# High-weight products first where low weights are late, q and k factors kept in PSUM, another split of the last output weights

### What does this kernel compute?

```python
def _swiglu(x, wi, wo):
    a, b = jnp.split(x @ wi, 2, axis=-1)
    return (jax.nn.silu(a) * b) @ wo
# _diff_attention: 8 heads, two maps each, head size 64
    q = _rms_norm(q.reshape(bsz, t, A_HEADS, 2, A_HD), qk_norm[0])
    k = _rms_norm(k.reshape(bsz, t, A_HEADS, 2, A_HD), qk_norm[1])
...
        logits = jnp.einsum("bqhmd,bkhmd->bmhqk", qb, k).astype(jnp.float32) * scale + bias
...
# around every mixer
    h = h + mix @ w_out[layer]
```

### What was edited?

Where a feed-forward follows an output projection (four of six), TensorE starts its first two chunks when the high weights are there: in the first half of a chunk it issues all high-weight products of the tiles, waits for the low weights, and issues the low-weight products. The second tile of the third output chunk is done likewise. In the differential mixer the factors of q and k are computed in place in PSUM instead of into an SBUF tile. Of the last mixer's second output chunk, GpSimd splits the first tile (VectorE before) and VectorE the second, after the last head's maxima (GpSimd before).

```diff
@@ first_tiles
-            return {..., "wo2": 11 + c, "wo3": 14}[stage.name]
+            return {..., "wo2": 10 + c, "wo3": 13}[stage.name]
@@ SyncE, out_projection: the chunk's loads
+                    if n == 2 and c == 3:
+                        sp.wait_ge(wo2_tile, 1)
@@ GpSimd
             g = st["wo2"].first + 1
-            gp.wait_ge(rest_ready, g)
-            split(g, n, 3 * n // 2)
-            gp.wait_ge(tile_rest, first_tiles(st["wo2"], 1))
-            split(g, 3 * n // 2, 2 * n).then_inc(rest_ready, 1)
+            gp.wait_ge(tile_head, 5)
+            gp.tensor_tensor(w_lo[g % 2][:, 0:n], raw[g % 2][:, 0:n], w_hi[g % 2][:, 0:n].bitcast(F32), ALU.subtract).then_inc(wo2_tile, 1)
@@ ScalarE, diff_mixer (qk_norms = bank[:, 6:8, 0:TOK], in PSUM)
-                        settle(act.activation(aln[:, :, :], bank[:, 6:8, 0:TOK], ACT.Ln, ...))
-                        act.activation(aln[:, :, :], aln[:, :, :], ACT.Exp, scale=-0.5).then_inc(a_rms, 1)
+                        settle(act.activation(qk_norms, qk_norms, ACT.Ln, ...))
+                        act.activation(qk_norms, qk_norms, ACT.Exp, scale=-0.5).then_inc(a_rms, 1)
@@ VectorE, diff_mixer
-                                                         in1=aln[:, m, :], op0=ALU.mult, op1=ALU.mult)
+                                                         in1=qk_norms[:, m, :], op0=ALU.mult, op1=ALU.mult)
...
-                        else:
-                            g, t = stage.first + h + 2, slice(0, KT * P)
-                            v.wait_ge(tile_head, 5)
-                            v.tensor_tensor(w_lo[g % 2][:, t], raw[g % 2][:, t], w_hi[g % 2][:, t].bitcast(F32), ALU.subtract).then_inc(tile_rest, 1)
                         v.wait_ge(a_logits, h + 1)
...
                         ins.then_inc(a_max, 1)
+                        if h == 7:
+                            g, t = st["wo2"].first + 1, slice(KT * P, 2 * KT * P)
+                            v.wait_ge(head_ready, g + 1)
+                            v.tensor_tensor(w_lo[g % 2][:, t], raw[g % 2][:, t], w_hi[g % 2][:, t].bitcast(F32), ALU.subtract).then_inc(rest_ready, 1)
@@ TensorE
+            def heads_first(to, slot, at, moving, cols, order, before, lows_ready, start=True, stop=True):
+                hi, lo = moving
+                for i, k in enumerate(order):
+                    if before:
+                        before(i, k)
+                    w = w_hi[slot][:, at + k * P:at + (k + 1) * P]
+                    mm(to, lhsT=w, rhs=hi[:, k, cols], start=start and i == 0, stop=False)
+                    mm(to, lhsT=w, rhs=lo[:, k, cols], start=False, stop=False)
+                lows_ready()
+                for i, k in enumerate(order):
+                    ins = mm(to, lhsT=w_lo[slot][:, at + k * P:at + (k + 1) * P], rhs=hi[:, k, cols], start=False,
+                             stop=stop and i == len(order) - 1)
+                return ins
@@ early
-                if p == 4 or (n, p) == (2, 2):
+                if (n, p) == (2, 2):
+                    pe.wait_ge(wo2_tile, 1)
+                elif p == 4:
@@ out_projection
+                        elif i == 2:
+                            pe.wait_ge(head_ready, g + 1)
+                            cols = outs[n][2]
+                            ins = heads_first(bank[:, out_banks[n][2 * i + q], 0:width(cols)], g % 2, q * KT * P, (y_hi, y_lo), cols, order, None,
+                                              lambda: pe.wait_ge(rest_ready, g + 1))
+                            continue
@@ feed_forward
+                late = f.prep not in (6, 9)
                 def up(c, s, before=None, between=None):
-                    pe.wait_ge(rest_ready, ups.first + c + 1)
+                    def lows_ready():
+                        pe.wait_ge(rest_ready, ups.first + c + 1)
+                    heads = late and isinstance(c, int) and c < 2
+                    if heads:
+                        pe.wait_ge(head_ready, ups.first + c + 1)
+                    else:
+                        lows_ready()
                     pe.wait_ge(drained, ups.first + c - 1)
                     pieces = [range(KT)] if before is None else [range(KT - 2), range(KT - 2, KT)]
                     for tiles in pieces:
                         for q in range(2):
-                            ins = product(bank[:, 2 * s + q, 0:n], ..., start=0 in tiles, stop=KT - 1 in tiles)
+                            at = (bank[:, 2 * s + q, 0:n], ...)
+                            flags = {"start": 0 in tiles, "stop": KT - 1 in tiles}
+                            ins = heads_first(*at, lows_ready, **flags) if heads and q == 0 and 0 in tiles else product(*at, **flags)
```

More of the change, by code:

```diff
@@ L162, in two_blocks @@
             aqkv = sb("aqkv", [P, 2, 3, TOK], F32, ph)
-            asq, aln, avn = sb("asq", [P, 2, TOK], F32, ph), sb("aln", [P, 2, TOK], F32, ph), sb("avn", [P, 3, P], F32, ph)
+            asq, avn = sb("asq", [P, 2, TOK], F32, ph), sb("avn", [P, 3, P], F32, ph)
             al, apd = sb("al", [P, 2, LOG], F32, ph), sb("apd", [P, LOG], F32, ph)
@@ L207, in two_blocks @@
         tile_head, tile_rest = sem("tile_head"), sem("tile_rest")
-        stick_head = sem("stick_head")
+        stick_head, wo2_tile = sem("stick_head"), sem("wo2_tile")
         weights_used, drained = sem("weights_used"), sem("drained")
@@ L290, in two_blocks @@
         soft_tail = bank[:, 4:6, 0:384]
+        qk_norms = bank[:, 6:8, 0:TOK]
         def input_tile(n):
@@ L343, in first_tiles @@
         def first_tiles(stage, c):
-            return {"mem0": c + 1, "wo0": 3, "wo1": 4, "up2": 5, "diff": 5 + c - 1, "wo2": 11 + c, "wo3": 14}[stage.name]
+            return {"mem0": c + 1, "wo0": 3, "wo1": 4, "up2": 5, "diff": 5 + c - 1, "wo2": 10 + c, "wo3": 13}[stage.name]
         def mixer_order(stage, u):
@@ L853, in diff_mixer @@
                         act.wait_ge(a_sums, h + 1)
-                        settle(act.activation(aln[:, :, :], bank[:, 6:8, 0:TOK], ACT.Ln, bias=eps[:, 0:1], scale=1.0 / HD))
-                        act.activation(aln[:, :, :], aln[:, :, :], ACT.Exp, scale=-0.5).then_inc(a_rms, 1)
+                        settle(act.activation(qk_norms, qk_norms, ACT.Ln, bias=eps[:, 0:1], scale=1.0 / HD))
+                        act.activation(qk_norms, qk_norms, ACT.Exp, scale=-0.5).then_inc(a_rms, 1)
                     if b > 0:
@@ L2096, in up @@
                         for q in range(2):
-                            ins = product(bank[:, 2 * s + q, 0:n], (ups.first + s) % 2, q * KT * P, xg, f.cols, tiles,
-                                          before if q == 0 else None, start=0 in tiles, stop=KT - 1 in tiles)
+                            at = (bank[:, 2 * s + q, 0:n], (ups.first + s) % 2, q * KT * P, xg, f.cols, tiles, before if q == 0 else None)
+                            flags = {"start": 0 in tiles, "stop": KT - 1 in tiles}
+                            ins = heads_first(*at, lows_ready, **flags) if heads and q == 0 and 0 in tiles else product(*at, **flags)
                             if between and q == 0:
@@ L2106, in feed_forward @@
                     up(1, 1)
-                elif f.prep == 9:
+                elif not late:
                     up(0, 0, operand(f.prep))
```

### What does the profiler show before the change?

How to read it: one execution, slowest core, us unless ns; L and a number is a source line. 1 busy time by engine, 2 the same in 40 slices (tenths; PEclk the granted TensorE clock), 3 DMA queues, 4 the chain that set the end, 5 groups by cost and what they waited for, 6 DMA issues and landing times.

```text
span 1703.3 us, 34375 instructions
## 1 busy us (share of the span) xinstructions
PE 1672.1 (98%) x13441; PEld 1630.8 (96%) x13441; DVE 956.5 (56%) x1188; ACT 835.8 (49%) x1161; POOL 736.2 (43%) x489
## 2 busy tenths in 40 slices
PE   7999999999999999999999899999999999999999
PEld 6999999999999999999999899999999988899999
DVE  6685555633655556545466745555555567665553
ACT  5444454455544544443466544444444446654442
POOL 6235553354555545553332355533554324245520
PEclk9999999999999999999999999999999999999999
DMA  7658876643887756676643466665667741356673
GB/s 204 174 162 228 233 200 189 166 118 94 217 223 200 205 148 173 173 200 171 176 108 89 111 183 174 189 183 148 173 173 190 184 108 51 100 149 191 179 209 112
DMA packets 538562, 283.55 MB, mean 166 GB/s; under 512 B 12112, under 2 KB 532817, under 8 KB 538481
## 3 DMA queue, kind: packets, MB, share of 16 engines
q1 hardware_dynamic: 538065, 281.30, 60.6%
q0 software_dynamic: 352, 1.09, 0.3%
q10 hardware_dynamic: 64, 0.02, 0.0%
HBM read 281.29 MB, written 5.53 MB: 168 GB/s over the span
## 4 chain that ended last, share of the span: by engine, by line
PE 79%; DVE 7%; ACT 7%; DMA 3%; SPq 1%; issue 1%; POOL 1%; POOLq 0%; ACTq 0%; DVEq 0%
PE bank L1599 24%; PE bank L1601 24%; PE bank L1600 24%; ACT w_hi L702 3%; DVE w_lo L1112 3%; PE bank L1969 2%; ACT al L885 1%; PE bank L1625 1%; DMA raw<-in_w_down 1%; SPq L380 1%; PE bank L1932 1%; DMA raw<-in_ffn_wi 1%; DVE xg_lo L1123 1%; DVE aqkv L1316 1%; DMA raw<-in_a_in 1%
## 5 line engine op out<-in xcount | busy, mean ns | idle before, releaser
L1599 PE MATMUL bank<-xg_hi,w_hi 128*128 128x272 f32 (+1 forms) x2576 | 740.7, 288 | 7.5 <-DVE w_lo L1112 7.5
L1601 PE MATMUL bank<-xg_hi,w_lo 128*128 128x272 f32 (+1 forms) x2576 | 734.6, 285 | 0.0
L1600 PE MATMUL bank<-xg_lo,w_hi 128*128 128x272 f32 (+1 forms) x2576 | 732.8, 284 | 0.0
L1112 DVE TENSOR_TENSOR w_lo<-raw,w_hi 128x2048 fp32r<-128x2048 f32 (+3 forms) x200 | 501.1, 2505 | 260.5 <-ACT w_hi L702 260.2
L702 ACT ACTIVATE w_hi<-raw 128x2048 fp32r<-128x2048 f32 (+3 forms) x212 | 442.0, 2085 | 266.1 <-PE bank L1601 252.7
L1599 PEld LDWEIGHTS bank<-xg_hi,w_hi 128*128 128x128 f32 x2576 | 485.7, 189 | 11.7 <-DVE w_lo L1112 8.5
L1601 PEld LDWEIGHTS bank<-xg_hi,w_lo 128*128 128x128 f32 x2576 | 486.0, 189 | 0.0
L1600 PEld LDWEIGHTS bank<-xg_lo,w_hi 128*128 128x128 f32 x2576 | 484.8, 188 | 0.7
L585 POOL TENSOR_TENSOR up<-gate,up 128x256 f32<-128x256 f32 (+1 forms) x132 | 304.2, 2305 | 257.6 <-ACT gate L1038 257.5
L1599 PE MATMUL bank<-act_hi,w_hi 128*128 128x256 f32 (+1 forms) x1056 | 300.9, 285 | 0.2
L1600 PE MATMUL bank<-act_lo,w_hi 128*128 128x256 f32 (+1 forms) x1056 | 300.7, 285 | 0.0
(11 more groups left out here) (294 smaller groups left out, 1843.8 us busy)
## 6 DMA issues: line engine op xcount, KB each, us to landing
raw<-in_ffn_wi SPq DMA_DIRECT2D x176, 512.0 KB, 4.9
raw<-in_ffn_wo SPq DMA_DIRECT2D x32, 1408.0 KB, 7.2
raw<-in_w_gate SPq DMA_DIRECT2D x44, 512.0 KB, 4.1
raw<-in_w_up SPq DMA_DIRECT2D x44, 512.0 KB, 5.3
raw<-in_w_down SPq DMA_DIRECT2D x16, 1408.0 KB, 7.1
raw<-in_a_w_in SPq DMA_DIRECT2D x24, 512.0 KB, 5.4
raw<-in_a_in SPq DMA_DIRECT2D x20, 512.0 KB, 6.4
raw<-in_w_o SPq DMA_DIRECT2D x16, 512.0 KB, 4.9
```

The costliest lines, as they stand in the source:

```text
L1112: v.tensor_tensor(w_lo[slot][:, 0:n], raw[slot][:, 0:n], w_hi[slot][:, 0:n].bitcast(F32), ALU.subtract).then_inc(rest_ready, 1)
L1599: mm(to, lhsT=w_hi[slot][:, w], rhs=hi[:, k, cols], start=start and i == 0, stop=False)
L1600: mm(to, lhsT=w_hi[slot][:, w], rhs=lo[:, k, cols], start=False, stop=False)
L1601: ins = mm(to, lhsT=w_lo[slot][:, w], rhs=hi[:, k, cols], start=False, stop=stop and i == len(order) - 1)
```

### How long did it take before?

| what | value |
|---|---|
| median of 3 runs | 1703.96 us |
| the profiled execution, its own time | 1705.07 us |
| span of its profile | 1703.3 us |
| TensorE matmul busy | 1672.1 us (98%) |
| VectorE / ScalarE / GpSimd busy | 956.5 / 835.8 / 736.2 us |
| mean granted TensorE clock | 0.997 |
| 1022 to 1064 us: TensorE busy, matmuls | 42.00 us, 335 |
| 937 to 979 us (end of the differential mixer): TensorE busy | 36.55 of 42 us |
| 426 to 468 us (start of a feed-forward): TensorE busy | 40.42 of 42 us |

### What was expected?

TensorE was taken to bound the kernel, so only idle time could be won: 6.8 + 0.6 + 1.5 + 0.9 = 9.8 us, less about 1 us, from 1703.96 to 1695.1 us, 8 in 10 between 1692.3 and 1699.5.

### Did it help?

Run time stayed within half a per cent, down by 0.43%.

The changed kernel takes 1696.90 us (median of 5 runs, 1695.19 to 1698.50) against 1703.96 us before, a ratio of 0.9957, 95% interval 0.9946 to 0.9968: 7.1 us are won. The profiled execution took 1696.90 us, with a span of 1695.1 us, 8.2 us less than that of before.

What follows compares the result with a forecast made beforehand.

Steps and rivals of the forecast that it cites:

- The low-weight waits: Mostly at a feed-forward's first two chunks: high products issued first cover TensorE's waits for low weights; 6.8 us won.
- The second tile of the third output chunk: Output weights: the same reordering takes TensorE's wait for the second tile; 0.6 us won.
- q and k factors in PSUM: Differential mixer: VectorE's pair takes less than its usual 1.92 us, shortening TensorE's 2.2 us wait; 1.5 us won.
- The rival: Differential mixer, factors alone in PSUM: ScalarE's shorter functions are the gain, VectorE's pair keeps 1.92 us; at most 0.8 us won.
- The other split of the second output chunk: Mixer's end: VectorE loses a 1.23 us split before the last head's logits, shortening the probabilities' wait; about 0.9 us won.
- Gains that return downstream: After the removed waits: about 1 us of waits returns, since the next weights have little slack.
- The other side: Third and fourth chunks: all removed waits return, GpSimd's slower tile adds 0.6 us; 1704.6 us; slower had chance 0.03.

### Why was the prediction nearly right?

The forecast was 1695.1 us, 8.9 us faster, with 8 in 10 for 1692.3 to 1699.5; measured were 1696.90 us, 7.1 us faster, and in a second series 1696.54 us, 8.0 us faster.

**Main cause.** TensorE bounds the kernel and its work is unchanged (1672.1 and 1671.7 us busy), so the gain is its idle time removed. More than half comes from the second weight chunk of four feed-forwards: TensorE no longer waits there (1.3, 1.6, 1.4 and 1.6 us before) for VectorE to subtract the high weights, because 16 products that need only high weights go first. With that alone the kernel took 1698.71 us against 1704.24, 5.5 us less. Most of the rest comes from the differential mixer, where VectorE's factors of q and k in PSUM and a moved split of weights shorten waits of TensorE: with its two edits alone 1700.78 us, 3.5 us less.

**The low-weight waits, 6.8 us forecast, 5.1 us found** (the four starts in the trace: 1.27, 1.24, 1.25 and 1.33 us, each good to some 0.3 us). This is the step that missed. The prediction said that 12 high products, 1.5 us, cover the first chunk's waits of 1.0 and 0.4 us as the 16 cover the second's. It looked only at the weights. (Of the 7.3 us of waits it counted 6.8, and does not say where the other 0.5 us stays.) Twelve high products ask for six tiles of low activations in 1.5 us, where 18 products took 2.25 us, and VectorE makes the last of these tiles behind the very split that TensorE no longer waits for. The wait changed its name: 2.2 us for low activations in five waits. In the fourth feed-forward these two tiles took VectorE 1.92 us beside GpSimd's sum of squares, and the next two 0.92 us with GpSimd idle: the same doubling that the change removes for q and k below. What the first chunk would do without it was not tried. High products first in the first chunk alone won nothing (1704.70 us against 1704.24), and taking them out of the changed kernel made it faster, 1695.33 against 1696.54 us.

**The second tile of the third output chunk, 0.6 us forecast, nothing kept.** The wait went, but the next chunk's low weights come from the same VectorE no sooner, and TensorE waits 0.51 us there. VectorE adds the third chunk's result 8.87 us after the first add in both kernels. TensorE's timeline in the changed kernel, one chunk later:

```profile
955.50 0.36 PE L1600 MATMUL bank<-y_hi,w_hi 128*128 128x272 f32 x1 [0.51 <-DVE w_lo L1113]
```

**q and k factors in PSUM, 1.5 us forecast, 2.1 us found in the mixer** (alone: 1702.24 against 1704.24 us). The mechanism was right, the term too small. The listed waits for q and k fell by 1.6 us, from 2.2 to 0.6, near the forecast, but they are not all of it: in the five heads concerned the logits' matmuls start 0.83, 0.28, 0.64, 0.65 and 0.64 us after the matmul ahead of them, and 0.22 us with the factor in PSUM, 1.94 us in all. The record of the matmul ahead, 0.29 us long, hides the first part of each delay. VectorE's pair of products took 1.92 us in the heads where GpSimd was splitting weights, 0.91 us where it was not, and with the factor in PSUM 0.91 us beside a busy GpSimd. The Trainium skill, SBUF — State Buffer, "Who interferes with whom", says that a VectorE instruction with two SBUF inputs contends with a GpSimd instruction that reads SBUF, and that with at most one it does not; the trace agrees, 1.92 against 0.91 us. GpSimd's tile ended at 870.36 us and the first product of the pair beside it at 870.65 us, 1.51 us after its start. The rival, that ScalarE's functions on PSUM are the gain, does not reach this size: its two functions went from 0.69 to 0.66 and from 0.66 to 0.61 us, 0.08 us in each of eight heads.

**The other split of the second output chunk, 0.9 us forecast, 1.2 us found** (3.32 us for both mixer edits less 2.12 us for PSUM alone). VectorE's 1.2 us left the path from the last head's logits to its probabilities and now fills time in which VectorE waits for the exponentials. GpSimd's tile, 2.38 us, was expected 0.2 us too late; one weight load of TensorE waited 0.27 us for it, and the trace shows no idle time of the matmuls there.

**Gains that return downstream, about 1 us forecast** (9.8 less 8.9 is 0.9). In the changed kernel's two profiles the rest of the first feed-forward is 0.16 and 0.99 us longer, since a weight load already issued does not land sooner when the engines are ready sooner. In the kernel with only the second chunk reordered such a load landed 6.6 us after issue, and its chunk cost 1.1 us of new wait. With the mixer's edits alone the fourth feed-forward's start was 0.84 us longer, behind a load that landed 0.87 us later; as the same edits in the changed kernel went with an earlier landing, this is variation between executions and not shown to be a cost of the mixer's gain.

**The other side.** That all removed waits come back at the third and fourth chunks, 1704.6 us, did not happen but for the 0.16 to 0.99 us above: what starts those chunks (ScalarE's statistics and table load) hangs on TensorE's second chunk, and moved up with it: the first feed-forward's fourth chunk was rounded from 134.84 us in place of 136.19.

### What carries over to other kernels?

When an engine that bounds the kernel waits for the later of two operands, put the work first that needs only the earlier one, but count how fast the new order asks for every other operand: the wait can pass from weights to activations made by the same engine, as in the first chunk here. Try such an order place by place, since one of two places carried all of its gain and the other cost 1.2 us in the changed kernel. Where two engines work on SBUF at once and one instruction has two SBUF inputs, leaving a small factor in PSUM can halve its time, as 1.92 us became 0.91 us here. And where a stretch waits for a load, compare its landing in several profiles before laying a difference to an edit.

### What did the runs show of the hardware?

TensorE's clock can fall after short gaps in a kernel that is 98% busy. With the first chunk reordered alone, a gap of 1.44 us and one of 0.40 us were followed by some 3 us at a granted clock of 0.50, 1.2 GHz, though longer or similar gaps elsewhere had no such effect: 1.35 us at 976.19 in the kernel before, 1.87 us in the fourth feed-forward with the mixer's edits alone, 0.84 and 0.41 us close together in the changed kernel. The last mixer's start shows the same in three of eight profiles, those of before, of the change and of the mixer's parts; in the kernel before, the sparse stretch and the two that follow it (same columns as above: busy time and matmuls of TensorE first, the clock third from the end):

```profile
1399.00:1401.00 2.00, 0.48 (x6) 0.15 (x4) 2.00 (x7) 1.03 (x2) 0.00 (x0) 1.00 0.63 165
1401.00:1403.00 2.00, 2.00 (x10) 0.67 (x11) 2.00 (x7) 1.55 (x3) 0.00 (x0) 0.63 0.25 97
1403.00:1405.00 2.00, 2.00 (x3) 0.30 (x2) 2.00 (x8) 1.43 (x2) 0.00 (x0) 0.51 0.00 0
```

In the other five the clock there is 1.00 in every such stretch and the mixer is 0.82 to 0.87 us shorter. The edits do not reach that mixer. With the second chunk alone reordered the sparse stretch holds the same 0.48 us of matmuls in 2 us, and the clock stays at 1.00. So the gaps alone do not decide it, and what does is open. Nearly 0.9 us of a difference between two profiles can be the clock alone, and a single pair of profiles is not enough for effects of this size.

Where VectorE's products of two SBUF inputs met a GpSimd instruction, the summary of the kernel before shows it only in its longest: of 16 products the median was 496 ns and the longest 1519 ns.

```profile
L1316 DVE SCALAR_TENSOR_TENSOR aqkv<-aqkv,small,aln x16: 489/496/1519, 841.5 to 937.7; 128x272 f32<-128x272 f32 x16
```
